# Starting the first row gather from the two best key places, and making a group's spread weights one dot after the group

## The edit

Candidate 0 of a pair's list is always the sum of the best of either half, so its expert is known from the two best places. For pair 0 VectorE computes `first_index` from them, right behind the search for places, and GpSimd issues the `down` and `up` gathers of slot 0 with it, ahead of the wait for the indices of the first eight slots and of the wait for the second query product. The `down` ring is shifted by one so that slot 0 lies in `down_rest`, which no weights occupied. From slot 1 on the order of issue is as it was, but with the `up` gather of slot 0 already made. Second, `weigh` of group g stands behind dot 4g+4 instead of dot 4g+7.

```diff
+        first_index = sb("first_index", [P, 1], U32)
...
-        down_slot = lambda n: query_first[:, n % DOWN_RING] if n % DOWN_RING < KD else down_rest[:, n % DOWN_RING - KD]
+        down_at = lambda n: (n + KD) % DOWN_RING
+        down_slot = lambda n: query_first[:, down_at(n)] if down_at(n) < KD else down_rest[:, down_at(n) - KD]
...
+        first_made = sem("first_made")
...
-            rows = lambda n: bass.IndirectOffsetOnAxis(ap=index[:, n // TOP, n % TOP:n % TOP + 1], axis=0)
-            for n in range(SLOTS + LAG):
+            rows = lambda n: bass.IndirectOffsetOnAxis(ap=index[:, n // TOP, n % TOP:n % TOP + 1] if n else first_index[:], axis=0)
+            pool.wait_ge(first_made, 1)
+            pool.indirect_dma_start(down_slot(0), None, down_dram, rows(0)).then_inc(down_in[0], 16)
+            pool.indirect_dma_start(up_slot(0), None, up_dram, rows(0)).then_inc(up_in[0], 16)
+            for n in range(1, SLOTS + LAG):
                 if n < SLOTS:
-                    if n == 0:
-
+                    if n == 1:
                         pool.wait_ge(asked.sem, asked.after("rows", 1))
+                        pool.wait_ge(dve_done.sem, dve_done.after("index1", 0))
                     if n % EIGHT == 0:
                         pool.wait_ge(dve_done.sem, dve_done.after(f"index{1 + n // EIGHT % 2}", n // TOP))
                     if n >= DOWN_RING:
                         pool.wait_ge(dotted, n - DOWN_RING + 1)
                     pool.indirect_dma_start(down_slot(n), None, down_dram, rows(n)).then_inc(down_in[n % DOWN_RING], 16)
                 m = n - LAG
-                if m >= 0:
+                if m >= 1:
                     if m >= UP_RING:
                         pool.wait_ge(up_used, m - UP_RING + 1)
...
+                if p == 0:
+                    own("at1")
+                    dve.scalar_tensor_tensor(out=first_index[:], in0=place[:, 0, 0:1], scalar=float(KEYS), in1=place[:, 1, 0:1],
+                                             op0=ALU.mult, op1=ALU.add).then_inc(first_made, 1)
...
                 dot(n)
                 next(choice, None)
-                if n % G == G - 1 and n >= G:
+                if n % G == 0 and n:
                     weigh(n // G - 1)
             weigh(SLOTS // G - 1)
```

## What the kernel has to compute

```python
q = (xt @ w_query).reshape(PEER_BLOCK, PEER_HEADS, PEER_QDIM)
s1 = jnp.einsum('phd,hkd->phk', q[..., :PEER_HALF], keys_1)
s2 = jnp.einsum('phd,hkd->phk', q[..., PEER_HALF:], keys_2)
v1, i1 = lax.top_k(s1, PEER_TOPK)
v2, i2 = lax.top_k(s2, PEER_TOPK)
cand = (v1[..., :, None] + v2[..., None, :]).reshape(PEER_BLOCK, PEER_HEADS, PEER_TOPK * PEER_TOPK)
cand_idx = (i1[..., :, None] * PEER_NKEYS + i2[..., None, :]).reshape(PEER_BLOCK, PEER_HEADS, PEER_TOPK * PEER_TOPK)
top_s, pos = lax.top_k(cand, PEER_TOPK)
expert_idx = jnp.take_along_axis(cand_idx, pos, axis=-1)
gate = jax.nn.softmax(top_s, axis=-1)
u = expert_down[expert_idx]
act = jax.nn.gelu(jnp.einsum('pd,phkd->phk', xt, u), approximate=False)
vv = expert_up[expert_idx]
return jnp.einsum('phk,phkd->pd', gate * act, vv)
```

## The kernel as it stood

| what | value |
|---|---|
| median of 3 runs | 628.28 us (625.58 to 628.33) |
| time of the profiled execution | 628.9 us |
| its span, slowest core (core 0) | 627.1 us |
| spans of the 8 cores | 627.1, 621.4, 615.0, 624.7, 626.4, 616.3, 618.9, 625.8 us |
| busy over the span of core 0 | PE 74%, DVE 55%, POOL 34%, ACT 27% |
| software DMA queue (the gathers) | 18432 packets, 67.12 MB |

### Profiler output for the unedited kernel

The page is one execution under the profiler, slowest core; times in us unless marked ns, Lnnn a source line. Parts: engine busy times, 40 slices in busy tenths (PEclk is TensorE's granted clock), DMA queues, the critical chain, the costliest instruction groups (busy, mean ns, idle before and its releaser), DMA issues. The chain is left out here.

```text
span 627.1 us, 8845 instructions; the slowest of 8 cores (615.0 to 627.1 us)
## 1 busy us (share of the span) xinstructions
PE 462.2 (74%) x3320; PEld 288.6 (46%) x3320; DVE 343.3 (55%) x861; ACT 167.4 (27%) x308; POOL 215.3 (34%) x214
## 2 busy tenths in 40 slices
PE   2697999899999999998899887830754444345536
PEld 1354687668876787765676545520210100011101
DVE  3748476468767875753643212485655555564341
ACT  2536542246254425535212131203000100100000
POOL 0431704010404050010100000178788877666800
PEclk9798799999999999999999999985866766666767
DMA  8812984505320631095030497699999999999992
GB/s 232 248 34 74 257 273 158 202 1 180 126 68 2 214 94 64 33 310 196 1 136 1 132 346 233 225 295 324 361 321 321 327 322 331 324 320 317 332 313 78
DMA packets 30842, 127.40 MB, mean 203 GB/s; under 512 B 4408, under 2 KB 5176, under 8 KB 27088
## 3 DMA queue, kind: packets, MB, share of 16 engines
q0 software_dynamic: 18432, 67.12, 32.7%
q1 hardware_dynamic: 12368, 59.72, 29.6%
HBM read 126.54 MB, written 0.28 MB: 202 GB/s over the span
## 5 line engine op out<-in xcount | busy, mean ns | idle before, releaser
L1802 DVE SCALAR_TENSOR_TENSOR pf_product<-query_w,pf_h_rows 128x1024 f32<-128x1024 f32 x57 | 70.0, 1227 | 72.8 <-DMA query_w<-in_down,pf_index 71.0
L1616 PE MATMUL ps<-out_w,pf_spread 128*64 128x512 f32 x160 | 59.1, 882 | 55.9 <-DVE pf_spread L1813 38.4
L1546 POOL DMA_INDIRECT query_w<-in_down,pf_index x57 | 60.6, 1064 | 75.6 <-DVE pf_rest L1765 52.4
L53 PE MATMUL ps<-h_lo,w_hi 128*128 128x512 f32 x160 | 72.2, 451 | 10.5 <-issue 4.3
L55 PE MATMUL ps<-h_hi,w_hi 128*128 128x512 f32 x160 | 64.1, 401 | 0.0
L54 PE MATMUL ps<-h_hi,w_lo 128*128 128x512 f32 x160 | 64.1, 401 | 0.0
L1616 PE MATMUL ps<-pf_up_rest,pf_spread 128*64 128x512 f32 x96 | 35.5, 875 | 34.8 <-DVE pf_spread L1813 25.6
L1616 PEld LDWEIGHTS ps<-out_w,pf_spread 128*64 128x64 f32 x160 | 14.3, 193 | 99.7 <-DVE pf_spread L1813 44.9
L1551 POOL DMA_INDIRECT out_w<-in_up,pf_index x40 | 46.9, 1174 | 12.3 <-issue 11.9
L453 POOL TENSOR_SCALAR late<-late,mb_gcol 128x128 f32<-128x128 f32 x32 | 23.4, 747 | 73.9 <-DMA late<-rows_dram 73.9
L53 PEld LDWEIGHTS ps<-h_lo,w_hi 128*128 128x128 f32 x160 | 30.9, 193 | 27.7 <-issue 16.1
(11 more groups left out here) (279 smaller groups left out, 916.5 us busy)
## 6 DMA issues: line engine op xcount, KB each, us to landing
late<-in_w_small SPq DMA_DIRECT2D x18, 1024.0 KB, 7.8
late<-in_w_kv SPq DMA_DIRECT2D x24, 512.0 KB, 8.5
late<-in_w_proj SPq DMA_DIRECT2D x3, 2048.0 KB, 12.6
out_w<-in_w_out SPq DMA_DIRECT2D x2, 2048.0 KB, 13.8
query_w<-in_w_query SPq DMA_DIRECT2D x2, 2048.0 KB, 25.5
late<-in_w_query SPq DMA_DIRECT2D x2, 2048.0 KB, 18.1
mb_x<-in_xT SPq DMA_DIRECT2D x4, 512.0 KB, 10.0
late<-rows_dram SPq DMA_DIRECT2D x8, 256.0 KB, 5.8
```

The lines of the kernel that those rows point to most:

```text
L53: pe.matmul(out, w_hi, x_lo, start=first, stop=False)
L1546: pool.indirect_dma_start(down_slot(n), None, down_dram, rows(n)).then_inc(down_in[n % DOWN_RING], 16)
L1616: ins = pe.matmul(ps[halves[half], bank, part], x, weights[:, columns[half]][:, part], start=first, stop=last)
L1802: dve.scalar_tensor_tensor(out=product[:, n % 2, :], in0=down_slot(n), scalar=1.0, in1=h_rows[:], op0=ALU.mult, op1=ALU.mult, accum_out=do ...
```

## A guess before measuring

The prediction took the gathers' DMA to bound the stage from first gather to last: 628.28 - 2.8 (head) - 3.6 (tail) = 621.9, set to 622.3 us for late `up` rows, range 618.5 to 626.5.

## On the chip

The edit saved 0.53% of the run time.

The kernel after the change takes 624.49 us (median of 20 runs, 622.28 to 628.27) against 628.28 us before; the ratio is 0.9947 with a 95% interval of 0.9929 to 0.9966, which is 3.3 us (2.1 to 4.5) less; the two medians lie 3.8 us apart. In some executions the cores of one die are granted a lower clock and take some per cent longer; the ratios leave these out, the medians in us do not. The spans of the profiled execution are 614.9 to 622.6 us, core 7 the slowest.

A forecast was written before the change was run, and what follows sets the result against it.

The forecast's parts named there:

- From the first gather on, DMA bounds the stage: First to last gather: the gathers' DMA sets the pace, 0.99 busy at 324 GB/s, 1.62 us per gather of 0.524 MB.
- Head: two gathers, 3.2 us, less 0.4, gives 2.8: Before the first gather: slot 0's two gathers fill idle DMA time, 3.2 us, less 0.4 us delaying other indices: -2.8 us.
- Tail: one group of matmuls less, 3.6 us: Behind the last dot: group 14 works between landings, only 16 matmuls stay, 10.1 falls to 6.6 us: -3.6 us.
- the last `up` rows landing late: At the kernel's end: late rows may keep some of the gain, moving the forecast from 621.9 to 622.3 us.
- The strongest way to the other side: the first weights now stand in front of dots 5 to 7, and the queue may run dry: Group 0's weigh awaits a late GELU; a stall some 8 us longer empties the DMA queue: about 631 us; slower 0.04.
- The forecast's sum, 22 gathers of 1.62 us (36 us): At group 0's GELU wait: gathers already issued hold 36 us of work, reaching about 437, just past the stall's end.

## Afterwards

### Why the prediction was right, and which of its terms was not

**The result and its main cause.** The kernel became 0.53% faster (ratio 0.9947, 0.9929 to 0.9966), 3.3 us, and took 624.49 us, where 622.3 us (618.5 to 626.5) was forecast. Direction and range held; the forecast gain of 6.0 us was almost twice the measured one. The main cause of the gain is that the two gathers of slot 0 moved into a window in which the DMA engines stood idle, in front of a stage that DMA bounds nearly to its end: in the 14 us behind the last search for places the DMA engines lacked 5.2 us of work before and 2.0 us after. With the early gathers alone the kernel took 626.09 us, ratio 0.9958 (0.9934 to 0.9983), or 2.6 of the 3.3 us.

**"From the first gather on, DMA bounds the stage": right.** Between 500 and 600 us the DMA engines are 0.99 busy at 324 GB/s, before and after, so a gather of 0.524 MB costs 1.62 us, and what is moved ahead of the stage is gained at its end.

**"Head: two gathers, 3.2 us, less 0.4, gives 2.8": right.** The first gather now starts 0.9 us after the last search for places instead of 4.9 us, and the third about when the first did (5.1 us), so the delay of the other indices cost 0.25 us. The window of 3 us that was 0.01 busy is 0.89 busy. Timed alone it gave 2.6 us.

**"Tail: one group of matmuls less, 3.6 us": this term failed, it measured about 1.** The step that failed is that only 16 matmuls would stay behind the last dot, because the group before would be done between landings. After the change 28 of the 32 still stand behind it. GpSimd issues seven `up` gathers behind the last `down` gather, and their rows land behind the rows of the last dot, so weights that are ready earlier find no rows to work on. The length of what is left was taken from TensorE's rate: 1.8 us to its first matmul and 6.6 us for 16, or 8.4 us from the start of the last dot. But the landings follow each other at 1.25 us, so the last comes 8.8 us after the last dot could start, and one slot of 1.08 us follows: 9.9 us, which is what the tails of six of eight cores took.

With matmuls of half the width in three of the last four slots a slot's work fell from 1.08 to 0.65 us, and the wait for its rows rose from 0.18 to 0.60 us: the tail stayed at 9.9 us. Earlier weights alone, without the early gathers, gave a ratio of 0.9987 (0.9963 to 1.0011), or 0.8 us, and a tail of 10.16 us; by that interval the gain could be nothing. What the earlier weights did change is that TensorE starts before the last dot's own weights are made. Before, it was the later of two limits that lay close together: it could only start 1.8 us behind the last dot, did 32 matmuls in one piece at first at the lower clock, and ended at 11.25 us in the mean, 1.3 us behind the limit of the landings. Of this 1.0 us was got.

The forecast had set aside 0.4 us for "the last `up` rows landing late", and the term came out 2.6 us short. 1.5 us of it are the landings (9.9 instead of 8.4 us), 0.7 us is that it was sized on the slowest core, whose tail of 11.9 us was longer than the mean, and 0.3 us are the two cores on which TensorE's slow first 12 matmuls held the end at 11.2 and 11.3 us.

This could have been read beforehand. In the kernel before, the last two dots of core 0 start 2.5 us apart (608.58 and 611.09 us) and wait for their rows, with two gathers landing in between, or 1.25 us each, and a window of core 7 at the end still shows DMA work (DMA share and GB/s are the last two numbers):

```profile
608.58 1.23 DVE L1802 SCALAR_TENSOR_TENSOR pf_product<-pf_down_rest,pf_h_rows 128x1024 f32<-128x1024 f32 x1 [1.82 <-DMA pf_down_rest<-in_down,pf_index]
...
617.00:619.00 2.00, 2.00 (x12) 0.61 (x10) 0.00 (x0) 0.00 (x0) 0.00 (x0) 1.00 0.06 25
```

Here are the windows of the kernel after, core 7:

```profile
610.00:612.00 2.00, 2.00 (x6) 0.62 (x8) 0.59 (x2) 0.11 (x1) 0.00 (x0) 0.54 0.25 102
612.00:614.00 2.00, 1.87 (x10) 0.51 (x8) 0.00 (x0) 0.00 (x0) 0.00 (x0) 1.00 0.15 59
614.00:616.00 2.00, 1.91 (x8) 0.20 (x4) 0.00 (x0) 0.00 (x0) 0.00 (x0) 1.00 0.07 27
```

A DMA share of 0.07 looks like a DMA that is done. It is about 1 in 16, and one sixteenth of a gather each 1.25 us is 0.524 MB / 16 / 1.25 us = 26 GB/s, just the 27 GB/s of that row. One engine of the 16 is still at work on its share of the last gathers, and each gather waits for it. The packets in that trace bear this out: from 614.3 us on no two of the gathers' packets overlap, and they come as eight of 4096 bytes, a sixteenth of a gather, closed by one of 4 bytes each 1.26 us. A packet took 159 ns there and 200 ns between 500 and 600 us, as 1.25 us stands to 1.62. Why one engine is behind the others stays open. The Trainium skill, DMA: Bandwidth & Descriptors, section "Why a DMA increments its semaphore by 16 and not by 1", states that the engines which carry a DMA finish independently and that only the full count means that all data has landed; the trace agrees, with rows landing at 1.25 us steps while the share is 0.07.

**"The strongest way to the other side: the first weights now stand in front of dots 5 to 7, and the queue may run dry": it happened, in part.** On the four cores of one die the first GELU was late; VectorE waited 14.7 us for it, GpSimd 9.9 us for the next dot, and from 435 to 440 us the DMA was 0.51 busy on the slowest core. These cores lacked 2.6 to 4.5 us of DMA time, the others 0.5 to 0.8 us. The forecast's sum, 22 gathers of 1.62 us (36 us) that reach just past the end of the wait, used the right count: 22 gathers were issued when GpSimd stopped on each of these cores. But the wait that it took was too short. It was that of core 0 before, which ended 34.2 us behind the last search for places; on cores 1 and 3 of the same execution it ended 49 us behind it. After the change the gathers begin 0.9 us behind the search, so 22 of them last until about 36.5 us behind it. The wait ended at 36.9 to 38.8 us and the next gather was issued 2 us later. With the GELU of group 0 ahead of the last query product the wait was gone on all cores, the missing DMA time was 0.5 to 1.3 us, and the ratio was 0.9918 (0.9891 to 0.9946); with group 0 alone weighed late it was 0.9925 (0.9894 to 0.9955). Both are better than the whole change's 0.9947 by their middles, but their intervals overlap with its, and they were timed on other occasions, on which the kernel before took longer. By the executions that the ratios use, their medians were 625.2 and 624.2 us against its 624.5 us. A kernel with narrower last matmuls that kept the wait, timed beside the one with the early GELU, measured 0.9921 (0.9891 to 0.9950). That the early weights of group 0 empty the queue is shown; that this costs the kernel time is not.

What makes the first GELU late stays open. In the kernel after, core 7, ScalarE waited 14.55 us for TensorE's last query product, some of whose matmuls came one by one, with 1.4 to 1.8 us of idle time before each and no wait that the profile names. A late first GELU struck one die in seven of the eight executions profiled, die 0 or die 1, and no run here took the cause of the slow query product away.

### What to carry to other kernels

Where a stage is bound by DMA to its end, bytes moved into an idle window ahead of it can be gained nearly in full (here 2.6 of 3.2 us); read the window's DMA share and price them by the stage's own rate. When work is to be moved ahead of the last arrival, check first that its own inputs land ahead of it, and size the gain against the next limit: count the transfers that are issued behind the one awaited, and take their landing step from the last waits of the trace. And before a step that waits for a slow engine is moved ahead of the work that frees buffers, ask how long the queue lasts from its new start, and take the wait from the core where it is longest.

### What the runs showed of the hardware

- Two products whose outputs lie in different halves of the partitions, 64 columns of weights each, run side by side: a slot with one of them took 1.07 us and with both 1.08 us. Leaving one out is no test of TensorE's load; halving the width took it from 1.08 to 0.65 us.
- The last gathers landed at steps of 1.25 us, quicker than the 1.62 us of the full stage, while the DMA share fell to 0.07. A small share did not mean that nothing was awaited. The packets of the last gathers came one after another, eight of 4096 bytes per gather at 159 ns each, where in the full stage such a packet took 200 ns.
- With its matmuls in single slots as rows land, and not 16 in a row, TensorE was granted 0.50 to 0.59 of its clock between 500 and 600 us instead of 0.63 to 0.72, and a slot that began after a wait took 1.98 us in most cases, where 1.08 us was seen at the high clock. With the early gathers alone it was 0.65 to 0.71, with the earlier weights alone 0.50 to 0.53.
